# A third of eight one-hot tiles given to ScalarE, and a copy whose scatter moves from its read to its write

## The diff under test

ScalarE builds HO in the steps with q mod 8 of 0, 3 and 6 instead of 0 and 4, that is 36 steps instead of 24; VectorE builds it in the other 60 instead of 72. The copy from PSUM to `stg` moves the same elements in another order: before, it walked the 128 keys outside and the 4 tokens inside, so it read PSUM with a stride of 128 elements and wrote runs of 4; now it walks the tokens outside, reads PSUM contiguously and writes single elements 32 apart.

```diff
     def second_by(q):
-        return GT[1 if q % 8 in (0, 4) else 2]
+        return GT[1 if q % 8 in (0, 3, 6) else 2]
...
             e.wait_ge(*T.of("g", q))
-            e.activation(stg[tg % 2][:, :, 4 * t4:4 * t4 + 4], in4(R6.bank("g", q)).rearrange("p t n -> p n t"),
+            e.activation(stg[tg % 2][:, :, 4 * t4:4 * t4 + 4].rearrange("p n t -> p t n"), in4(R6.bank("g", q)),
                          ACT.Copy).then_inc(*R6.out(A, "g", q))
```

## The program it belongs to

```python
expert = e1 * PEER_N_KEYS + e2                 # PEER_N_KEYS = 128
gate = jax.nn.softmax(vals, axis=-1)
...
def block(args):
    hb, eb, gb = args
    u = u_tab[eb]
    act = jax.nn.gelu(jnp.einsum('td,ted->te', hb, u), approximate=False)
    v = v_tab[eb]
    return jnp.einsum('te,ted->td', gb * act, v)
```

## Baseline

| | |
|---|---|
| time, median of 3 runs | 2755.74 us (2755.03 to 2757.46) |
| profiled execution: its time, its span | 2757.46 us, 2755.7 us |
| TensorE matmul, busy | 2657.7 us, 96% of the span |
| VectorE, ScalarE, GpSimd, busy | 1855.7 us (67%), 1136.2 us (41%), 526.6 us (19%) |
| granted TensorE clock, mean | 0.988 |
| first and last product of the gates stage start | 1271.9 and 1456.3 us |

### Profiler output for the unedited kernel

One profiled execution on the slowest core, in us unless ns is written; L12 is line 12 of the kernel. 1 busy time (PEld: TensorE's weight loads), 2 busy tenths in 40 slices (PEclk: granted clock), 3 DMA queues, 4 the chain that ended last, 5 costly groups with the idle time before them and its releaser, 6 DMA issues.

```text
span 2755.7 us, 36005 instructions
## 1 busy us (share of the span) xinstructions
PE 2657.7 (96%) x13669; PEld 2283.7 (83%) x13669; DVE 1855.7 (67%) x3474; ACT 1136.2 (41%) x1881; POOL 526.6 (19%) x410
## 2 busy tenths in 40 slices
PE   8999999999998999999998999999999999999997
PEld 6887888887777999999998888888888657788886
DVE  3445665655654778786996988888987494544434
ACT  5544444343223454546663333333332464432222
POOL 0111110010000778773000111111110033000000
PEclk9999999999999999999999999999999999999999
DMA  4112211005553587775778899889986211222220
GB/s 169 54 54 75 79 40 38 31 31 181 210 212 126 200 291 285 277 256 192 271 270 317 345 343 346 322 341 334 341 327 216 94 46 62 84 92 92 103 97 31
DMA packets 141212, 501.14 MB, mean 182 GB/s; under 512 B 13256, under 2 KB 66928, under 8 KB 111472
## 3 DMA queue, kind: packets, MB, share of 16 engines
q1 hardware_dynamic: 122608, 364.60, 37.3%
q0 software_dynamic: 18432, 134.23, 12.3%
HBM read 450.53 MB, written 48.25 MB: 181 GB/s over the span
## 4 chain that ended last, share of the span: by engine, by line
PE 79%; DVE 14%; DMA 3%; ACT 3%; issue 1%; POOL 1%; SPq 0%; ACTq 0%; DVEq 0%; POOLq 0%
PE bank L250 21%; PE bank L252 21%; PE bank L251 21%; DVE HA L2148 3%; DVE xn L1552 2%; PE bank L1130 2%; PE bank L1146 1%; DMA w_raw<-in_w_in_dram 1%; DVE HO L2145 1%; PE bank L2658 1%; DVE uhl L1678 1%; DVE whl L246 1%; PE bank L1136 1%; ACT whl L240 1%; PE bank L352 1%
## 5 line engine op out<-in xcount | busy, mean ns | idle before, releaser
L250 PE MATMUL bank<-HH,uhl 128*128 128x384 f32 x1024 | 346.1, 338 | 1.9 <-POOL uhl L1678 1.9
L252 PE MATMUL bank<-HH,uhl 128*128 128x384 f32 x1024 | 343.5, 335 | 0.0
L251 PE MATMUL bank<-HL,uhl 128*128 128x384 f32 x1024 | 343.1, 335 | 0.0
L250 PE MATMUL bank<-vhl,awhl 128*128 128x512 f32 x768 | 299.9, 391 | 8.9 <-DVE awhl L2392 7.9
L251 PE MATMUL bank<-vhl,awhl 128*128 128x512 f32 x768 | 299.9, 390 | 0.0
L252 PE MATMUL bank<-vhl,awhl 128*128 128x512 f32 x768 | 299.7, 390 | 0.0
L1734 POOL DMA_INDIRECT gs<-in_uv_dram,idx x128 | 153.6, 1200 | 752.2 <-DVE x L1759 486.5
L2332 ACT ACTIVATE vhl<-vraw 128x1024 fp32r<-128x1024 f32 x128 | 135.7, 1061 | 316.9 <-PE bank L252 278.8
L1678 POOL TENSOR_TENSOR uhl<-ur,uhl 128x1024 fp32r<-128x1024 f32 x69 | 167.6, 2438 | 322.6 <-ACT uhl L1672 322.3
L246 DVE TENSOR_TENSOR whl<-w_raw,whl 128x2048 fp32r<-128x2048 f32 x49 | 114.0, 2326 | 169.2 <-ACT whl L240 169.2
L250 PE MATMUL bank<-HH,whl 128*128 128x512 f32 x528 | 213.9, 405 | 4.5 <-DVE whl L246 4.0
(11 more groups left out here) (434 smaller groups left out, 6018.9 us busy)
## 6 DMA issues: line engine op xcount, KB each, us to landing
ur<-in_peer_u_dram SPq DMA_DIRECT2D x128, 512.0 KB, 5.0
vraw<-in_peer_v_dram SPq DMA_DIRECT2D x128, 512.0 KB, 6.4
w_raw<-in_w_in_dram SPq DMA_DIRECT2D x36, 1024.0 KB, 4.9
xn<-in_ada_rows_dram SPq DMA_DIRECT2D x48, 512.0 KB, 4.7
g_scratch<-stg SPq DMA_DIRECT2D x12, 2048.0 KB, 8.7
gti<-g_scratch SPq DMA_DIRECT2D x16, 1536.0 KB, 12.0
wf_raw<-in_f_w_in_dram SPq DMA_DIRECT2D x22, 1024.0 KB, 4.8
act_scratch<-ag SPq DMA_DIRECT2D x96, 192.0 KB, 3.0
```

What stands on the lines that cost most here:

```text
L250: e.matmul(out, l[0], r[0], start=start, stop=False)
L251: e.matmul(out, l[0], r[1], start=False, stop=False)
L252: return e.matmul(out, l[1], r[0], start=False, stop=stop)
```

## On the chip

The kernel now needs 0.57% more time.

The changed kernel takes 2771.7 us (median of 4 runs, 2766.96 to 2775.35) against 2755.78 us before: ratio 1.0057, interval 1.0042 to 1.0072, that is 12 to 20 us slower. The profiled execution took 2777.7 us, above the four; its span is 2776.0 us, 20.3 us more than the span before.

A forecast was written before the change was run, and what follows sets the result against it. The prediction took TensorE to run the gates stage almost without waits, 7.74 us from group to group. Sum: 2755.7 + 10.2 (late tile) - 1.5 (VectorE) = 2764.4, with restarting 2765.0 us; range 2759.0 to 2770.5.

The forecast's parts named there:

- The main cause: Gates stage: residue-6 tile, built directly behind an up projection's ScalarE work, is ready at 1307.08; TensorE wants it at 1306.23.
- the copy's new form: ScalarE's copy to `stg`: price not in the rows, ScalarE has slack for some, wait ends before it matters; nothing booked.
- The term for the waits: Gates stage: TensorE waits 0.85 us for the residue-6 tile once in eight steps, 12 times: 10.2 us added.
- restarting: TensorE after the waits in the gates stage: a little added, taking the sum from 2764.4 to 2765.0 us.
- VectorE's relief: Gates stage: 12 fewer tiles, 8.4 us of VectorE; at most about 1.5 us were lost and can come back.
- the sentence that let it pass: On the gates-stage copy: price not in these rows, ScalarE has slack for some, the wait ends before the copy matters.

## Afterwards

### Why the forecast had the direction right and the time too low

The forecast was 2765.0 us with a range to 2770.5; the time was 2771.7 us. The main cause of the loss is that TensorE waits for a tile which ScalarE begins too late: the new tiles alone cost 11.6 of the 15.9 us. The prediction named this cause. The step that failed is the copy's new form, whose cost it put at nothing: with the new tiles and the old copy the kernel took 2766.8 us, within the range, and with the new copy 2771.7 us. The intervals of these two overlap, but the new copy cost time with the old tiles (2.6 us) and with the third tile one step earlier (3.9 us) as well. The term for the waits, 10.2 us, was too small too: the trace shows 13.4 us.

**The main cause was foreseen, and it is the larger part.** The prediction read that ScalarE builds a tile three steps ahead, in order, and that the tile of residue 6 (the steps with q mod 8 of 6) falls directly behind the up projection's GELU and rounding. The changed kernel's trace shows TensorE idle in the fourth step of every other group until ScalarE's ReLU ends. With the new distribution of tiles alone and the old copy, the kernel took 2766.8 us, 11.6 us more than the 2755.16 us of the kernel before beside it. With residue 5 in place of 6 and the old copy, so with just as many tiles on ScalarE, it took 2755.58 us against the same 2755.16: the loss comes from one tile's place in ScalarE's order, not from ScalarE's load.

**The term for the waits was too small.** The prediction put one wait at 0.85 us: the fourth step of a group, due 2.68 us behind the group's start, would begin at the moment at which the tile is finished. In the changed kernel's trace the tile is finished 3.52 us behind the start of the group that began at 1314.30, close to the 3.53 us that the prediction's rows give; but TensorE starts 0.15 us after that, at 3.67 us, 0.99 us late. From there to the next group it takes some 0.08 us more than in an unbroken group. So a group with a wait takes about 8.80 us instead of 7.74. The 0.82 us of idle time on record is less than this loss, because it is counted from the modelled end of the last matmul, about 0.16 us behind the point where the next one would have begun. One wait of the twelve is longer, 1.44 us: there ScalarE also had to do a piece of the gathered tokens' work (L1772, L1776) between the rounding and the tile. All twelve make 13.4 us, not 10.2 and 0.6 for restarting; in this sum the last, which has no next group, is put at 1.1 us like the others. The stage grew by 13.4 us as well: the waits less VectorE's relief of 1.4 us make 12.0, and 1.3 lie in the first three steps and the projection behind them (9.7 us instead of 8.4, at a granted clock of 0.70 against 0.81). What brought that lower clock stays open: the same stretch took 9.6 us with the new tiles alone, 9.2 with the new copy alone, and 8.3 with residues 0, 3, 5 and the old copy.

**VectorE's relief was sized right but not worth what was booked.** The prediction gave back 1.5 us, from a start in TensorE's timeline and one in the chain, which stands 0.16 us later for the same group; the timeline alone gives 1.3 us. With residues 0, 3, 5 and the old copy the stage is 1.4 us shorter, 183.0 us against 184.4, but the kernel's time did not fall measurably (ratio 0.9997, interval 0.9988 to 1.0007). In the changed kernel VectorE's spare time turned into 14.9 us of waiting for TensorE.

**The copy was put at nothing, and the sentence that let it pass was half right.** The prediction said its price was not in the rows, that ScalarE had slack for it and that the wait ends before the copy matters. Within the stage of the changed kernel this held: the copy went from 589 to 1126 ns, and with or without it the changed distribution takes 197.8 or 197.7 us from first to last product. It held because TensorE was waiting anyway: with residues 0, 3, 5, where no tile is late, the stage is 183.0 us with the old copy and 185.9 with the new one. What failed is that the passage behind the stage, from the last product to ScalarE's first work on the expert weights, was not looked at. There the last five copies run one after the other, the last store of the gates starts after them, and the store of `ag` (the activations of the up projections) that ScalarE waits for stands behind that one in the queue. In the changed kernel:

```profile
1467.38 4.71 ACT stg L2194 x5
1472.11 8.23 DMA g_scratch<-stg
...
1487.12 9.62 DMA act_scratch<-ag
1497.16 1.36 ACT vhl L2332 x2
```

The four rows are the chain that ended last. In the kernel before, the last copy began 0.3 us behind the last product's start, at 1456.59 us, and the last store of the gates was issued 0.9 us behind it instead of 2.8 us. ScalarE waits for a store of `ag` in both kernels, first before, then changed:

```profile
1481.31 0.49 ACT L1701 ACTIVATE ag<-bank 128x384 f32<-128x384 f32 x1 [7.52 <-DMA act_scratch<-ag]
```
```profile
1496.77 0.49 ACT L1701 ACTIVATE ag<-bank 128x384 f32<-128x384 f32 x1 [9.99 <-DMA act_scratch<-ag]
```

The passage is 25.4 us in the kernel before and 27.9 us in the changed one. Over all the traces it is 23.0 to 25.4 us where the last copies are old and 26.0 to 27.9 us where they are new; beside the new tiles with the old copy (23.0) the changed kernel's is 4.9 us longer, as much as the two times lie apart, by one trace of each. The new copy alone, with the old tiles, cost 2.6 us (ratio 1.0012, interval 1.0003 to 1.0022).

**Part of it may come as a slower TensorE clock.** Over the 80 us behind the last product the granted clock was 0.91 in the changed kernel against 0.98 before: 0.07 x 80, some 5.6 us of full-speed time. TensorE stood idle 6.6 us for the first expert weights, 4.2 us before, and then 11 matmuls ran at a granted clock of 0.50 (1.2 GHz), before 8, which makes about 0.8 us. Later, from 1527.3 to 1533.2 us, 14 matmuls took 0.43 us each from start to start instead of 0.23, again at 0.50, 2.8 us in all. At least part of the rest lies in waits: from 1499.0 to 1501.2 us the clock was 0.55 while TensorE ran no matmul. The 14 slow matmuls come right behind a wait of 3.0 us; in the kernel before, a wait of 3.2 us at the same place was followed by matmuls at full speed, so that wait alone does not account for them. With the new copy the clock over the 80 us was 0.91 with the old tiles too, and 0.96 with residues 0, 3, 5; with the old copy, whether the tiles were at 0, 3, 6 or at 0, 3, 5, it was 0.98. These figures are from one profiled execution of each kernel, and no run changed the clock alone, so what it adds to the time is not shown.

**How the copy became slow.** Both forms move 128 x 512 elements. The old one reads PSUM with a stride of 128 elements and writes runs of four, 16 bytes; the new one reads contiguously and writes single elements 128 bytes apart. In the kernel before, other ScalarE copies of this size with contiguous reads took 586 to 600 ns, so the scattered read at 589 ns had cost nothing: there was nothing to gain, and the scatter went to the side where it is paid for. The Trainium skill, Advanced Engine Details and Errata, section "SBUF Cachelines", says that SBUF works in lines of 16 bytes, that accesses which stay in one line run at full rate, and that going to another line with every access costs. The trace agrees: runs of 16 bytes 589 ns, single elements 1113 to 1126 ns.

**What stays open.** The tiles alone cost 11.6 us and the copy alone 2.6; together they cost 15.9, and the intervals leave room for that to be a plain sum. The new tiles at residues 0, 3, 5 cost 0.4 us with the old copy and 4.3 with the new one. With the old copy in the last eight steps only, the passage fell to 23.3 us and the clock stayed at 0.98, yet the time was 2770.39 us (ratio 1.0055, interval 1.0041 to 1.0068), not clearly apart from 2771.7 nor from 2766.8. So it is shown that the late copies lengthen the passage, and not shown that this is all that the copy costs.

### What to carry to other kernels

When work moves to an engine with idle time, look not at its load but at the place in its program where the new piece lands: compare the time at which the engine gets there, plus the piece's length, with the time at which the consumer asks for it. Count a stop of a dense TensorE stream by the distance from start to start, which here grew by 1.06 us where the record shows 0.82 us of idle time. And before turning a copy's scatter from its read to its write, see whether the read was costing anything, and what stands behind the last copy of the stage.

### What the runs showed of the hardware

ScalarE's read of PSUM at a stride of 512 bytes ran as fast as a contiguous one (589 against 586 to 600 ns for 128 x 512), while its writes to SBUF in single fp32 elements 128 bytes apart took 1113 to 1126 ns. TensorE's granted clock fell to 0.50 around the wait for the first expert weights in both kernels: 1.0 us after a wait of 4.2 us in the kernel before, within a wait of 6.6 us in the changed one. In the changed kernel it fell once more, for 14 matmuls behind a wait of 3.0 us: it was 0.66 from 1525.3 to 1535.3 us, where the kernel before showed 1.00 at the same distance from its last product, behind a wait of 3.2 us.
